# Sample path beside the expert stage: four page buffers with issues on two queues, three key and value buffers, eight weight buffers

**Profile.** The page is one execution under the profiler, slowest core; times in us unless marked ns, Lnnn a source line. Parts: engine busy times, 40 slices in busy tenths (PEclk is TensorE's granted clock), DMA queues, the critical chain, the costliest instruction groups (busy, mean ns, idle before and its releaser), DMA issues.

```text
span 6031.8 us, 51797 instructions
## 1 busy us (share of the span) xinstructions
PE 3478.7 (58%) x16116; PEld 1671.8 (28%) x16116; DVE 2509.6 (42%) x5969; ACT 578.5 (10%) x1525; POOL 2361.9 (39%) x2221
## 2 busy tenths in 40 slices
PE   4699559895988387684444445444443364433334
PEld 2355348673434132231112212111211031000000
DVE  1011424343101686655443445344466554455510
ACT  1000122221000000000111111111100010000000
POOL 0000201000000256777443435334457676677764
PEclk7899765697999698896776777666655565656566
DMA  6611612103223599999877778777789999999997
GB/s 211 217 68 64 227 58 66 40 22 104 74 81 102 191 324 357 405 395 405 291 260 268 271 265 300 255 260 277 250 334 396 381 405 413 391 383 370 347 340 271
DMA packets 648294, 1529.05 MB, mean 253 GB/s; under 512 B 71129, under 2 KB 334777, under 8 KB 645930
## 3 DMA queue, kind: packets, MB, share of 16 engines
q0 software_dynamic: 305664, 1110.68, 48.7%
q1 hardware_dynamic: 313178, 340.75, 17.2%
q10 hardware_dynamic: 29232, 74.99, 3.6%
HBM read 1461.91 MB, written 112.96 MB: 261 GB/s over the span
## 4 chain that ended last, share of the span: by engine, by line
DMA 19%; POOL 15%; DVE 11%; PE 9%; issue 7%; SPq 6%; ACT 1%; DVEq 0%; POOLq 0%; ACTq 0%
POOL peer_ub L2487 8%; POOL peer_vb L2501 7%; DMA peer_arena<-in_cache_mla 6%; DVE peer_ub L2600 6%; DMA peer_ub<-in_peer_u,peer_eid 5%; PE peer_acc L2712 4%; DMA peer_vb<-in_peer_v,peer_eidT 3%; SPq L1175 3%; SPq L1168 2%; DMA peer_arena<-in_cache_dil 2%; DMA scores_scratch<-peer_arena 1%; PE peer_bank L1235 1%; PE peer_ptu L1268 1%; DVE peer_ix L2521 1%; DMA peer_arena<-in_w_out 1%
## 5 line engine op out<-in xcount | busy, mean ns | idle before, releaser
L2487 POOL DMA_INDIRECT peer_ub<-in_peer_u,peer_eid x1024 | 1135.8, 1109 | 1093.7 <-DVE peer_act_in L2600 758.3
L2600 DVE CUSTOM_DVE_ANT_0 peer_ub<-peer_ub,peer_x 128x1024 f32<-128x1024 f32 x1056 | 1232.4, 1223 | 706.6 <-DMA peer_ub<-in_peer_u,peer_eid 658.1
L2712 PE MATMUL peer_acc<-peer_vb,peer_Z 128*32 128x512 f32 x4224 | 843.1, 942 | 953.1 <-DMA peer_vb<-in_peer_v,peer_eidT 946.7
L2501 POOL DMA_INDIRECT peer_vb<-in_peer_v,peer_eidT x1056 | 1122.2, 1063 | 629.1 <-PE peer_acc L2712 332.3
L2712 PEld LDWEIGHTS peer_acc<-peer_vb,peer_Z 128*32 128x32 f32 x4224 | 152.1, 150 | 1472.3 <-DMA peer_vb<-in_peer_v,peer_eidT 1091.3
L267 PE MATMUL proj_acc<-proj_w,xT 128*128 128x436 f32 x1152 | 426.7, 534 | 96.3 <-DMA proj_w<-in_w_in 94.2
L1235 PE MATMUL peer_bank<-ident,peer_arena 128*128 128x128 f32 x1024 | 238.6, 346 | 176.6 <-DVE peer_arena L1413 153.8
L2505 POOL MEMSET peer_Z<- 128x4096 f32 x1 | 3.5, 3512 | 838.5 <-POOLq L88 838.5
L267 PEld LDWEIGHTS proj_acc<-proj_w,xT 128*128 128x128 f32 x1152 | 220.8, 192 | 301.9 <-issue 297.6
L487 POOL TENSOR_TENSOR lat_ytmp<-lat_y,lat_ytab 128x192 f32<-128x192 f32 x36 | 21.4, 594 | 689.2 <-DMA lat_ytab<-in_rope_dil 687.1
L1232 PE MATMUL peer_bank<-ident,peer_arena 128*128 128x128 f32 x128 | 40.3, 414 | 411.4 <-DVE peer_arena L1406 411.4
(11 more groups left out here) (440 smaller groups left out, 4562.6 us busy)
## 6 DMA issues: line engine op xcount, KB each, us to landing
peer_arena<-in_cache_mla SPq DMA_DIRECT2D x512, 144.0 KB, 6.3
out<-in_cache_dil ACTq DMA_DIRECT2D x8, 4088.0 KB, 85.5
peer_arena<-in_w_in SPq DMA_DIRECT2D x48, 512.0 KB, 8.9
peer_arena<-in_cache_dil SPq DMA_DIRECT2D x144, 128.0 KB, 14.1
peer_vb<-in_peer_v,peer_eidT POOLq DMA_INDIRECT x1056
peer_ub<-in_peer_u,peer_eid POOLq DMA_INDIRECT x1024
peer_arena<-in_w_peer_q SPq DMA_DIRECT2D x32, 512.0 KB, 9.3
proj_scratch<-proj_o ACTq DMA_DIRECT2D x8, 1962.0 KB, 12.4
```

The source lines that it names most:

```text
L2487: pool.indirect_dma_start(ub[n % RING_U][e][:, :], None, a.peer_u, bass.IndirectOffsetOnAxis(ap=at, axis=0)).then_inc(u_loaded[n % RING_U] ...
L2501: pool.indirect_dma_start(vb[n % RING_V][e][:, :], None, a.peer_v, bass.IndirectOffsetOnAxis(ap=eidT[t % 2][:, token:token + 1], axis=0)). ...
L2600: ins = dve.tensor_tensor_reduce(out=ub[n % RING_U][e][:, :], in0=ub[n % RING_U][e][:, :], in1=x[t % 2][:, :], scale=1.0, scalar=0.0, op0= ...
L2712: mm = pe.matmul(acc[c][e * NS:(e + 1) * NS, :], Z[:, e, j, :], vb[n % RING_V][e][:, c * 512:(c + 1) * 512], start=(j == 0), stop=(j == V_ ...
```

**Timings so far.**

| | before |
|---|---|
| median of 3 runs | 6031.23 us (6023.32 to 6039.54) |
| profiled execution | 6033.45 us, its span 6031.8 us |
| PE busy | 3478.7 us (58%) |
| DVE busy | 2509.6 us (42%) |
| POOL busy | 2361.9 us (39%) |
| ACT busy | 578.5 us (10%) |
| moved by DMA | 1529.05 MB, mean 253 GB/s |

**Task.**

```python
def mla_sample(q, row_new, cache, page_table, w_uk, w_uv):   # cache rows are 288 wide, pages have 128 rows
    q_cat = jnp.concatenate([jnp.einsum('bthn,chn->bthc', q[..., :QK_NOPE], w_uk), q[..., QK_NOPE:]], axis=-1)
    def one(args):
        qs, rn, pt = args
        keys = jnp.concatenate([cache[pt].reshape(-1, MLA_DIM), rn], axis=0)
        s = jnp.einsum('thc,kc->htk', qs, keys) * MLA_SCALE      # masked for the new tokens
        p = jax.nn.softmax(s, axis=-1)
        return jnp.einsum('htk,kc->thc', p, keys[:, :KV_LORA])
    return jnp.einsum('bthc,chv->bthv', lax.map(one, (q_cat, row_new, page_table)), w_uv)

def dilated_sample(q, k_all, v_all, window, dil):            # groups (128,1), (512,4), (2048,16)
    idx = L + jnp.arange(T)[:, None] - dil * jnp.arange(wr + 1)[None, :]
    s = jnp.einsum('bthe,btkhe->bhtk', q, k_all[:, idx]) * DIL_SCALE
    return jnp.einsum('bhtk,btkhe->bthe', jax.nn.softmax(s, axis=-1), v_all[:, idx])

# merge of the sample group
h = x + (sum_b sigmoid(gate_b(xn)) * (o_b @ w_o_b)) @ w_out

def peer(x, ...):                                            # 128 experts are chosen for each token
    a = gelu(jnp.einsum('td,tkd->tk', x, u_tab[eidx])) * gate
    return jnp.einsum('tk,tkd->td', a, v_tab[eidx])
```

**Patch.** Three things are changed, all of them in the side streams.

- Latent part: four page buffers instead of two. The pages of sequences 0 and 1 of each chunk are still issued by SyncE, those of 2 and 3 by ScalarE, both named for 2.4 periods ahead of the chunk instead of 1.4. One semaphore for each buffer takes the place of one for each buffer and sequence.
- Dilated and memory part: three buffers of keys, values and queries instead of two, with loads named for 2.4 periods ahead instead of 2.
- Merge: eight weight tiles instead of four, with loads named for 6.5 periods ahead instead of 3.

```diff
@@ sample_latent_streams
-    KB = 2
+    KB = 4
...
-    w = kv[1].rearrange(...)
+    w = kv[KB - 1].rearrange(...)
...
-    kv_loaded = sems(" ".join(f"kv_loaded{u}_{bb}" for u in range(KB) for bb in range(RB)), 0)
+    kv_loaded = sems(" ".join(f"kv_loaded{u}" for u in range(KB)), 0)
...
         if q >= KB:
             eng.wait_ge(s.attended, (q - KB) // NC * ST + (q - KB) % NC + 1)
-        elif q == 1:
+        elif q == KB - 1:
             eng.wait_ge(s.w_turned, 4)
         for bb, g, page in pages:
-            eng.dma_start(kv[u][:, bb, g, :], a.cache_mla[ds(page, 1), :, :].squeeze(0)).then_inc(kv_loaded[u * RB + bb], 16)
+            eng.dma_start(kv[u][:, bb, g, :], a.cache_mla[ds(page, 1), :, :].squeeze(0)).then_inc(kv_loaded[u], 16)
...
         for q in range(CHUNKS):
-            for bb in range(RB):
-                yield begin(q) - 1.4 * per + 0.1 * bb * per
+            for bb in range(RB // 2):
+                yield begin(q) - 2.4 * per + 0.2 * bb * per
                 load_pages(sp, q, [bb])
...
-        yield from zipped(copies(), exponents())
+        def pages():
+            yield start - 3 * per
+            act.wait_ge(s.loaded, N_LOADED)
+            for q in range(CHUNKS):
+                for bb in range(RB // 2, RB):
+                    yield begin(q) - 2.4 * per + 0.2 * (bb - RB // 2) * per
+                    load_pages(act, q, [bb])
+
+        yield from zipped(pages(), copies(), exponents())
...
-                for bb in range(RB):
-                    dve.wait_ge(kv_loaded[q % KB * RB + bb], 16 * PG * (q // KB + 1))
+                dve.wait_ge(kv_loaded[q % KB], 16 * PG * RB * (q // KB + 1))
@@ sample_window_streams
+    KB = 3
-    K, V, qb = [[sb(f"{n}{u}", [P, DT, GE]) for u in range(2)] for n in ("K", "V", "qb")]
+    K, V, qb = [[sb(f"{n}{u}", [P, DT, GE]) for u in range(KB)] for n in ("K", "V", "qb")]
...
-                yield k_at(q) - 2 * per
-                if 2 <= q < CH + 2:
-                    sp.wait_ge(s.scored, q - 1)
+                yield k_at(q) - (KB - 0.6) * per
+                if KB <= q < CH + KB:
+                    sp.wait_ge(s.scored, q - KB + 1)
...
-                yield v_at(q) - 2 * per
-                if 2 <= q < CH + 2:
-                    sp.wait_ge(s.weighed, q - 1)
+                yield v_at(q) - (KB - 0.6) * per
+                if KB <= q < CH + KB:
+                    sp.wait_ge(s.weighed, q - KB + 1)
@@ sample_tail_streams
-    RING = 4
+    RING = 8
...
             for w in range(TILES):
-                yield t_at(w) - 3 * per
+                yield t_at(w) - (RING - 1.5) * per
                 if w >= RING:
                     sp.wait_ge(s.used, w - RING + 1)
```

More of the change, by code:

```diff
@@ L1140, in sample_latent_streams @@
     kT = [kT_all[:, bb, :, :] for bb in range(RB)]
-    w = kv[1].rearrange("p b g c -> p (b g c)")[:, 0:2 * H_MLA * P].rearrange("p (k h c) -> p k h c", k=2, h=H_MLA)
+    w = kv[KB - 1].rearrange("p b g c -> p (b g c)")[:, 0:2 * H_MLA * P].rearrange("p (k h c) -> p k h c", k=2, h=H_MLA)
     wukT = kT_all[0:NOPE].rearrange("p b k c -> p (b k c)").rearrange("p (h c) -> p h c", h=H_MLA)
@@ L1501, in sample_window_streams @@
     steps = sems("steps").steps
-    K_loaded, V_loaded = sems("K_loaded0 K_loaded1", 0), sems("V_loaded0 V_loaded1", 0)
-    MK = [K[u].rearrange("p t c -> p (t c)").rearrange("p (m c) -> p m c", m=2) for u in range(2)]
-    MV = [V[u].rearrange("p t c -> p (t c)").rearrange("p (m c) -> p m c", m=2) for u in range(2)]
+    K_loaded, V_loaded = [sems(" ".join(f"{n}_loaded{u}" for u in range(KB)), 0) for n in ("K", "V")]
+    MK = [K[u].rearrange("p t c -> p (t c)").rearrange("p (m c) -> p m c", m=2) for u in range(KB)]
+    MV = [V[u].rearrange("p t c -> p (t c)").rearrange("p (m c) -> p m c", m=2) for u in range(KB)]
     cache = a.cache_mem.rearrange("b (m p) c -> b p m c", p=P)
@@ L1508, in sample_window_streams @@
     NK_, NV_ = lambda q: 2 if q < DB else DT + 1 if q < CH else 1, lambda q: 1 if q < DB or q >= CH else DT
-    k_count = lambda q: 16 * sum(NK_(c) for c in range(q % 2, q + 1, 2))
-    v_count = lambda q: 16 * sum(NV_(c) for c in range(q % 2, q + 1, 2))
+    k_count = lambda q: 16 * sum(NK_(c) for c in range(q % KB, q + 1, KB))
+    v_count = lambda q: 16 * sum(NV_(c) for c in range(q % KB, q + 1, KB))
     k_at = lambda q: start + per * (q // DB * 2 * DB + q % DB)
@@ L1523, in keys @@
             for q in range(CH + DB):
-                g, b, u = q // DB, q % DB, q % 2
-                yield k_at(q) - 2 * per
-                if 2 <= q < CH + 2:
-                    sp.wait_ge(s.scored, q - 1)
-                elif q >= CH + 2:
-                    sp.wait_ge(m.k1_turned, q - CH - 1)
+                g, b, u = q // DB, q % DB, q % KB
+                yield k_at(q) - (KB - 0.6) * per
+                if KB <= q < CH + KB:
+                    sp.wait_ge(s.scored, q - KB + 1)
+                elif q >= CH + KB:
+                    sp.wait_ge(m.k1_turned, q - CH - KB + 1)
                 if g < NG:
@@ L1540, in values @@
             for q in range(CH + DB):
-                g, b, u = q // DB, q % DB, q % 2
-                yield v_at(q) - 2 * per
-                if 2 <= q < CH + 2:
-                    sp.wait_ge(s.weighed, q - 1)
-                elif q >= CH + 2:
-                    sp.wait_ge(m.attended, q - CH - 1)
+                g, b, u = q // DB, q % DB, q % KB
+                yield v_at(q) - (KB - 0.6) * per
+                if KB <= q < CH + KB:
+                    sp.wait_ge(s.weighed, q - KB + 1)
+                elif q >= CH + KB:
+                    sp.wait_ge(m.attended, q - CH - KB + 1)
                 if g < NG:
@@ L1591, in tensor @@
                         pe.wait_ge(s.U_ready, g)
-                pe.wait_ge(V_loaded[q % 2], v_count(q))
+                pe.wait_ge(V_loaded[q % KB], v_count(q))
                 for t in range(DT):
                     for h in range(HD):
-                        mm = pe.matmul(bank[0][h * NS:(h + 1) * NS, 0:E], Z[:, h, b * DT + t, :], V[q % 2][:, t if g else 0, h * E:(h + 1) * E],
+                        mm = pe.matmul(bank[0][h * NS:(h + 1) * NS, 0:E], Z[:, h, b * DT + t, :], V[q % KB][:, t if g else 0, h * E:(h + 1) * E],
                                        start=(b == 0 and t == 0), stop=False)
@@ L1605, in tensor @@
             yield k_at(q) + 0.2 * per
-            pe.wait_ge(K_loaded[q % 2], k_count(q))
+            pe.wait_ge(K_loaded[q % KB], k_count(q))
             if b == 0:
@@ L1613, in tensor @@
                     h = 2 * half + n // 2
-                    mm = pe.transpose(bank[half][:, n * P:(n + 1) * P], MK[q % 2][:, n % 2, h * EM:(h + 1) * EM], r.ident)
+                    mm = pe.transpose(bank[half][:, n * P:(n + 1) * P], MK[q % KB][:, n % 2, h * EM:(h + 1) * EM], r.ident)
                 mm.then_inc(turned, 1)
@@ L1643, in tensor @@
                     c = h * NS + b * DT
-                    mm = pe.matmul(ptu[:, c:c + DT], MV[q % 2][:, n, h * EM:(h + 1) * EM], mpT[:, n, c:c + DT], start=(n == 0), stop=(n == 1))
+                    mm = pe.matmul(ptu[:, c:c + DT], MV[q % KB][:, n, h * EM:(h + 1) * EM], mpT[:, n, c:c + DT], start=(n == 0), stop=(n == 1))
             mm.then_inc(m.attended, 1)
@@ L1704, in vector @@
                 q = g * DB + b
-                u = q % 2
+                u = q % KB
                 yield k_at(q)
```

**Effect.** The kernel now needs 6.9% less time.

The changed kernel takes 5613.29 us (median of 3 runs, 5612.25 to 5620.82) against 6031.23 us: 0.9307 of the time before, with a 95% interval of 0.9287 to 0.9328, or 418 us less. The profiled execution took 5620.82 us, its span is 5619.0 us. The forecast was 5750 us with a range of 5660 to 5900 us: the direction holds, the size does not.

What follows compares the result with a forecast made beforehand. The prediction took DMA transfers to bound the latent part at 19.7 us a chunk: 295 us saved, plus 0 to 20 us for the other two changes, less 25 us for ScalarE's issues, about 280 us; 5750 us, range 5660 to 5900.

Steps and rivals of the forecast that it cites:

- the load wait: Latent part: loads and issues hold 10.2 us of a chunk in the chain; four buffers should remove this nearly whole.
- the dilated part and the merge: Dilated part and merge: DMA share already 1.00, earlier loads move no fewer bytes, so 0 to 20 us gained.
- The step that failed: Latent part: DMA busy share 0.77 sets a floor of 18.7 us a chunk, 19.7 at 0.95; 295 us saved.
- A second term: Latent part: ScalarE takes over half of the issues, some 3 us a chunk; 25 us taken off the gain.
- The fear that the issues on ScalarE hold back the copies behind them: Latent part, rival: bank exchanges slip some 3 us a chunk, no load wait won, about 6220 us; chance of slower 0.05.
- What the chain left beside the loads: Latent part: the chain of waits without loads, issues and table reads is 14.2 us a chunk, below the transfers' floor.

**Why the prediction had the direction right and the size wrong.**

**The main cause.** The kernel became 418 us faster because the page loads of the sample's latent attention left the path. With two buffers a load could begin only when the weighted sum two chunks back had freed its buffer. One chunk of the kernel before shows it: the sum ends at 3721.57 us, SyncE takes 8.0 us for the eight issues and the table reads between them, and the copy starts when the last page has landed, 15.4 us after the sum, 9.73 us of which VectorE sat idle.

```profile
3720.50 1.07 PE L1268 MATMUL peer_ptu<-peer_arena 128*32 128x256 f32 x16
...
3721.78 8.01 SPq L1175 DMA_DIRECT2D peer_arena<-in_cache_mla  x8
...
3736.99 0.29 DVE L1406 COPY peer_arena<-peer_arena 128x256 f32<-128x256 f32 x1 [9.73 <-DMA peer_arena<-in_cache_mla]
```

Over 62 chunks the median from that sum's end to the copy is 15.2 us. With the page loads left out the same two buffers need 6.0 us from sum to copy: this is all the lead that two buffers gave a load, against medians of 7.8 us for a chunk's eight issues and of 6.3 us from the issue of a page to its landing, 14 us together. With a third buffer the lead is 23.3 us. VectorE waited 480 us for pages, 56 times in 64 chunks, and the other engines, whose lists are fixed, fell behind with it, the gathers of the expert layer included. With a third or fourth buffer the wait is 3 us or nothing, and a chunk takes 17.4 us instead of 24.1 us: 6.7 us times 63 is 422 us. With nothing changed but a third page buffer the kernel took 0.9285 of the time before, with four buffers and all issues on SyncE 0.9307, with the whole change 0.9307. With two buffers and the page loads left out beyond the first two chunks it took 0.9306: the buffers hide the loads whole and do nothing else that the time shows.

The wait is a consistent bubble. The Trainium skill, "Perfetto Trace Analysis", section "Optimization Strategy" under "Identifying Performance Opportunities", says that the same gap repeating on the engine that should be saturated can mean that there is not enough on-chip memory for the next tile, by the count of buffers. The trace agrees as to the buffers: a gap before 56 of 64 copies, all but one gone with the third buffer. VectorE is not near saturation here, though; it was 44% busy in this part.

**What was right.** That the load wait stands on the path and vanishes nearly whole. That the dilated part and the merge gain next to nothing (0 to 20 us were counted for them): alone they gave 1.0018 of the time, and their stretch took 731 us before and 732 us after.

**The step that failed.** The forecast did not take the whole wait as won. It took the DMA engines' busy share in the latent part, 0.77, as the share of their capacity that was used, and made of it a floor of 0.77 times 24.3 us, 18.7 us a chunk, and 19.7 us at a share of 0.95. The part ran at 17.4 us a chunk, below both. So 4.6 us a chunk, 295 us in all, were forecast where 6.7 us a chunk, 417 us in all, were won. These 122 us are the bulk of the 138 us by which the forecast of 5750 us missed.

The floor was wrong in two ways. As a size: 274 GB/s at a share of 0.77 would make 356 GB/s at a full share, but the part then moved 370 GB/s at a share of 0.99, and the dilated part moved 399 GB/s at 1.01 to 1.02. Of the 2.3 us a chunk between 19.7 and 17.4 us, 0.8 us lie in stopping at a share of 0.95 and about 0.7 us in the higher rate; the remaining 0.8 us are not broken down. As a limit: with the page loads left out beyond the first chunks, the share falls to 0.87 and the rate to 309 to 310 GB/s, and a chunk still takes 17.2 to 17.3 us. The transfers of the pages set no floor at this pace at all. The rate would have been the better guide: the latent part moved 274 GB/s before, and the same trace has a stretch with 399 GB/s. By these two rows I estimate a floor of 274/399 of 24.1 us, 16.6 us a chunk, which 17.4 us does not contradict; no run was bound by it.

On the busy share, the Trainium skill says in "Perfetto Trace Analysis", section "Identifying the Most-Contended Engine", that with 16 DMA engines occupancy misleads and that the utilization of the memory bandwidth is to be used instead. The trace agrees that it misleads: at a share of 0.77 the rate was 274 of 399 GB/s, 0.69.

**A second term.** The forecast took 25 us off because half of the issues go to ScalarE, whose copies feed TensorE's banks, and counted about 10 us for the dilated part and the merge. Neither shows. With four buffers and all issues on SyncE a chunk takes 17.3 us, with half of them on ScalarE 17.4 us, which is 5 us in the whole part, and the ratio is the same. The fear that the issues on ScalarE hold back the copies behind them and cost the whole gain did not come true either. With two buffers the split alone is worth 136 us (0.9779 of the time before), because it shortens the stretch between the freed buffer and the copy (median 11.9 us instead of 15.2 us); with four buffers that stretch is hidden, and the split is worth nothing. The gains of the two parts do not add. The Trainium skill, "Trainium Kernel Development and Optimization", section "Key Constraints", says that issuing from several engines saves only the sequencer's issue time; both numbers fit it.

**The chain and the wait.** Before the change the chain of waits gave the loads and their issues 10.2 us a chunk, VectorE's wait for pages gave 7.5 us, and 6.7 us came back. What the chain left beside the loads, 14.2 us a chunk, was not reached: once the loads are hidden, the dot products and the sums of the experts take more of it, 25.2% and 19.4% of 17.4 us, 4.4 and 3.4 us a chunk, where they had 12.8% and 10.7% of 24.1 us, 3.1 and 2.6 us, before.

**What stays open.** At 17.4 us a chunk neither the page bytes nor their issues set the pace; what does is not shown. The chain names VectorE's dot products, TensorE's sums and the exchanges through two PSUM banks; none of them was changed by itself, so their shares in the pace are read, not shown.

**What to carry to other kernels.**

In a program whose engines run fixed merged lists, one late load holds up all streams. Here the engine's own wait for that load, summed over the chunks, was a close upper estimate of what one more buffer gave (480 us read, 418 us won); with the split of the issues alone it fell by 183 us and 136 us were won. How many buffers are enough can be read too: compare the time from the release of a buffer to its next use (6 us here with two) with the time for issues and flight (some 14 us). Add buffers before queues: one more page buffer had the whole gain, a second issuing queue a third of it, and both together no more than the buffer. For the floor behind such a change compare rates with the highest rate of a like stretch, not busy shares of the DMA engines, and ask first whether the bytes bind at all.

**What the runs showed of the hardware.**

A busy share of the 16 DMA engines cannot be scaled up to the rate that they reach. In the slower kernel before it was 0.77 with 274 GB/s in the latent part, and at 17.2 to 17.3 us a chunk without the page loads 0.87 with 309 to 310 GB/s; both would make 356 GB/s at a full share. With the loads and four buffers it was 0.99 to 1.00 with 370 to 373 GB/s, and in the dilated part 1.01 to 1.02 with 399 GB/s, so a share of 0.99 does not mark the highest rate.

The mean granted clock of TensorE in the latent part rose from 0.69 to 0.77 of full speed (stretches at 1.2 and at 2.4 GHz make up both), while TensorE was busy 48% of the part before and 61% after, and the mean of a turning matmul fell from 346 ns to 319 ns. What the clock gave of the gain was not tested by itself.
